# Turning a gathered K cache on VectorE in blocks of 32, with the sample logits as 32-row products in all 16 positions of the array

## The chip, the cores and the metric

The kernel runs on the 8 cores of one Trainium2 chip. Every core runs the same program on its own data; no core waits for another. The time of a run is the device time of the slowest core, in microseconds (us).

## The reference

One decoder layer for two groups of requests that share the weights: a prompt of 1024 tokens, and 8 samples with 8 new tokens each behind a past of 1024 tokens, whose keys and values lie in a paged cache (8 pages of 128 tokens per sample). Cut to its core:

```python
h = rmsnorm(x, norm1_w)
proj = h @ w_in                                   # b_g, c_g, u, q, k, v, gate_conv, gate_att
cu = c_g * u
y_conv = (b_g * causal_conv3(conv_prev, cu)) @ w_proj_conv
z = einsum('bhqd,bhkd->bhqk', q, k) * 64 ** -0.5 + bias   # 8 heads of 64
log_beta = log_sigmoid(z)
log_stay = where(causal, log_beta - z, 0)
log_after = cumsum(log_stay, axis=3, reverse=True) - log_stay
w = where(causal, exp(log_beta + log_after), 0)
o = einsum('bhqk,bhkd->bhqd', w, v)
x = x + (sigmoid(gate_conv) * y_conv + sigmoid(gate_att) * (o @ w_proj_attn)) @ w_out
x = x + square(relu(rmsnorm(x, norm2_w) @ w_up)) @ w_down
y = rmsnorm(x, norm_f_w)
```

For the samples, k and v are the 1024 cached rows, picked by the page table, and the 8 new ones. All data are float32.

## The kernel before

Each core owns one block of 128 prompt tokens and one sample of 8 new tokens (136 columns, `OWN`). Channels lie on partitions, tokens along the free dimension. First all cores compute values and keys of the whole prompt (lines 557 and 644), with operands split into a rounded high part and a remainder. Then comes the attention stage, which this change touches.

**Steps and units.** The attention stage has 11 steps (`STEPS`). A unit is one head of the prompt, or `S`, the sample with all its heads; `UNITS` puts `S` fifth, so its number is 4. In step i TensorE first transposes the finished weights of unit i - 2 (`LAG`), then makes the logits of unit i, then runs two to four products of the input projection as filling (`FILL[i]`; one product is 8 matmuls against 128 columns of weights, `in_chunk`, line 550), with the weighted sums of unit i - 2 behind the first of them. VectorE caps the logits (`cap_logits`), and in the next step scans and subtracts (`finish_weights`); ScalarE takes exponentials and logarithms, copies transposed tiles out of PSUM, and drains some of the products. All orders are written out by hand in program order, one list for each engine, with semaphores between them. An engine runs its list in order, so an instruction that waits holds up all behind it.

**The sample's keys.** GpSimd gathers the 8 pages of the K cache into `kc`, with tokens on partitions and 512 channels along each row. The logits need channels on partitions. TensorE turns every page by four transposes of 128x128 in steps 0 to 2 (`EXTRA_TURNS`, `turn_extra`, line 728), and ScalarE copies each turned page from PSUM into `kct` (line 888). The PSUM banks 2 and 3 are shared with the transposes of weights, in the order of the list `TURNS`. In step 4 `logits` makes the sample's logits of each pair of heads: a block-diagonal `qblk` (128 rows, 32 columns, made by VectorE in step 3, `sample_queries`) against 512 keys at a time, with four pairs in four column groups of the array (line 686), into banks 0 and 1.

**The weight ring.** SyncE loads the weights of the products in groups of two chunks (1 MB each, line 454) into a ring of 12 slots and one early extra. Its waits are in program order, so a load that waits holds up all loads behind it. Slots 1 and 2 (`KC_SLOTS`) lie where `kc` lies. They are first used by groups 8 and 9, that is chunks 16 to 19; so the load of group 8 waits until the last page is turned (`turned`, `LAST_PAGE`, line 444). Chunk 15 is the first product of step 4, chunk 16 the second, chunks 17 to 19 belong to step 5.

Of the kernel before, what the change touches and what calls it, by code (L numbers as in the profile page):

```python
# [119 lines left out]

Y_PARTS = [(0, 4 * OWN), (4 * OWN, KT * OWN)]
# [18 lines left out]
EXTRA_TURNS = {i: [("page", t) for t in ts] for i, ts in ((0, [0, 1]), (1, [2, 3, 4]), (2, [5, 6, 7]))}  # L140
EXTRA_TURNS[unit_no[S] + LAG + 2] = [("sums", S)]

# [8 lines left out]
LAST_PAGE = turn_no["page", N_PAGES - 1]  # L151
# [13 lines left out]
def build_program(n_rows):  # L165
# [21 lines left out]
    with ctx:  # L187
# [32 lines left out]
        m, x1, x1w, sq = (place(n, [P, KT * OWN]) for n in ("m", "x1", "x1w", "sq"))  # L220
# [61 lines left out]
        qblk = place("qblk", [P, NPAIR * QUAD])  # L282
# [18 lines left out]
        sqf = place("sqf", [P, KT * OWN])  # L301
# [31 lines left out]

        def new_tokens(t, x):

            return t[half(x)[0], :].rearrange("p (d n) -> p d n", n=QUAD)[:, :, x * NEW:(x + 1) * NEW]

# [25 lines left out]
        kc_in, vc_in = sem("kc_in"), sem("vc_in")  # L363
# [37 lines left out]
        with nc.Block() as block:  # L401

            @block.sync
            def _(sy):
# [22 lines left out]
                for g in range(N_GROUPS):  # L427
# [14 lines left out]
                    elif s == KC_SLOTS[0]:  # L442

                        sy.wait_ge(turned, LAST_PAGE + 1)
# [18 lines left out]
            def _(pool):  # L463
# [41 lines left out]
                g.memset(qblk[:, :], 0.0).then_inc(qblk_zero, 1)  # L505
                fetch(vc, cache_v, vc_in, V_CACHE_FROM)
# [26 lines left out]
            def _(pe):  # L533
# [126 lines left out]
                def logits(u):  # L660
# [15 lines left out]
                    else:  # L676
                        pe.wait_ge(turn_used, LAST_PAGE + 1)
                        pe.wait_ge(qblk_made, 1)
                        pe.wait_ge(kown_made, NPAIR)
# [4 lines left out]
                        for c in range(2):  # L684
                            for d in range(NPAIR):
                                pe.matmul(ps[pair(d), (Z_BANK + c) * 512:(Z_BANK + c + 1) * 512], tile(qblk, d, QUAD),  # L686
                                          tile(kct, d, PAST, c * 512, (c + 1) * 512), start=True, stop=True)
# [7 lines left out]
                def turn_bank(e):  # L695
                    n = turn_no[e]
                    if n >= 2:
                        pe.wait_ge(turn_used, n - 1)
                    return TURN_BANK + n % 2
# [15 lines left out]
                def turn_extra(e):  # L715
                    t = e[1]
                    if e[0] == "sums":

                        pe.wait_ge(o_made, sum_no[S] + 1)
                        pe.transpose(bank(turn_bank(e), 0, P), sums_s[:, :], ident[:, :]).then_inc(turned, 1)  # L720
                        return
                    if t == 0:
                        pe.wait_ge(kc_in, 16 * N_PAGES)

                        pe.wait_ge(k_out, NPAIR * N_CHUNK)
                    b = turn_bank(e)
                    for d in range(NPAIR):
                        ins = pe.transpose(bank(b, d * P, (d + 1) * P), kc[:, t * DA + d * P:t * DA + (d + 1) * P], ident[:, :])  # L728
                    ins.then_inc(turned, 1)
# [34 lines left out]
                for i in range(STEPS):  # L764
                    if i >= LAG:
                        turn_weights(i - LAG)
                    if i < len(UNITS):
                        logits(i)
                    turns = EXTRA_TURNS.get(i, [])
                    for x, e in enumerate(FILL[i]):  # L770
                        in_chunk(e)
                        if x == 0 and i >= LAG and UNITS[i - LAG] in SUMS:
                            weighted_sums(i - LAG)
# [53 lines left out]
            def _(act):  # L827
# [54 lines left out]
                def turn_out(e):  # L882
# [3 lines left out]
                    if e[0] == "page":  # L886
                        out = kct.rearrange("p (d s) -> p d s", s=PAST)[:, :, e[1] * P:(e[1] + 1) * P]
                        A(out, bank(b).rearrange("p (d s) -> p d s", s=P), ACT.Copy).then_inc(turn_used, 1)
                        return
# [57 lines left out]
                for i in range(STEPS):  # L947
# [16 lines left out]
                    if i == 0:  # L964
                        keys_high(NH - 2)
                        keys_high(NH - 1)
# [409 lines left out]
```

## Time and profile before

| | |
|---|---|
| time, median of 3 runs | 354.28 us (353.42 to 354.54) |
| time of the profiled execution | 354.53 us |
| its span, from the first to the last instruction | 352.7 us (slowest core; others from 351.1) |
| TensorE busy / weight loads | 343.1 us (97%) / 325.1 us (92%) |
| VectorE / ScalarE / GpSimd busy | 161.1 (46%) / 110.2 (31%) / 50.6 (14%) |
| DMA, mean over the span | 210 GB/s |

The time is some 2 us over the span, which lies around the program's own instructions. Busy shares are means over the whole span: VectorE's 46% says nothing of the attention stage. A matmul of plain float32 is two records in the trace, one for each of its passes; a piece of the chain such as "x16" is one product of 8 matmuls.

### The profile page before, as it was taken

Reading aid. Unit: us, or ns where it says so; the run is one execution under the profiler, and the core shown is the slowest. Engines: PE = TensorE matmul, PEld = TensorE weight load, DVE = VectorE, ACT = ScalarE, POOL = GpSimd, SP = SyncE. Lnnn points to the kernel's source line nnn. Section 1 sums busy time; section 2 is a strip of 40 time slices with the busy share of each in tenths; the row PEclk is TensorE's granted clock in tenths of the full one; section 3 lists DMA queues with packets and bytes.
Section 4 is the critical chain, followed back from the end, with each engine's and each line's share of the span. In section 5 each row is a group of like instructions: output and inputs, shape, how many; then the busy total and the mean of one; then the engine's idle time right before and its main releaser. Section 6 shows DMA issues by size and latency. Waiting matters only on the chain.

```text
span 352.7 us, 7122 instructions; the slowest of 8 cores (351.1 to 352.7 us)
## 1 busy us (share of the span) xinstructions
PE 343.1 (97%) x2697; PEld 325.1 (92%) x2697; DVE 161.1 (46%) x273; ACT 110.2 (31%) x205; POOL 50.6 (14%) x59
## 2 busy tenths in 40 slices
PE   7999999999999999999999999999999999999993
PEld 6788876999999999889999999999999999999992
DVE  2699999364244938788663152143333320000001
ACT  3644122022333876356564502311111100010001
POOL 2166617100000436001000001200000000001000
PEclk9999999999999999999999999999999999999997
DMA  7974337700007699999669999999999888700001
GB/s 181 272 246 152 122 119 243 236 0 2 0 0 244 229 253 271 342 315 321 243 195 276 330 308 335 342 334 340 328 346 327 265 301 276 239 2 0 2 0 63
DMA packets 12256, 74.06 MB, mean 210 GB/s; under 512 B 1704, under 2 KB 1720, under 8 KB 5056
## 3 DMA queue, kind: packets, MB, share of 16 engines
q1 hardware_dynamic: 10512, 68.57, 60.0%
q0 software_dynamic: 1568, 4.77, 4.6%
q8 instruction: 22, 0.36, 0.5%
q10 hardware_dynamic: 144, 0.28, 0.2%
q14 instruction: 10, 0.08, 0.1%
HBM read 72.49 MB, written 1.12 MB: 209 GB/s over the span
## 4 chain that ended last, share of the span: by engine, by line
PE 94%; DMA 3%; ACT 1%; issue 1%; DVE 0%; SPq 0%; DVEq 0%; ACTq 0%
PE ps L550 55%; PE ps L644 13%; PE ps L557 11%; PE ps L792 4%; DMA stage<-xw 3%; PE ps L708 2%; PE ps L746 2%; PE ps L674 2%; PE ps L617 1%; PE ps L728 1%; PE ps L608 1%; PE ps L757 1%; PE ps L686 1%; ACT xh L849 0%; PE ps L652 0%
## 5 line engine op out<-in xcount | busy, mean ns | idle before, releaser
L550 PE MATMUL ps<-hm,ring 128*128 128x136 f32 (+1 forms) x512 | 64.2, 280 | 0.0
L550 PEld LDWEIGHTS ps<-hm,ring 128*128 128x128 f32 x512 | 62.1, 189 | 1.4 <-issue 0.7
L550 PE MATMUL ps<-x1w,ring 128*128 128x136 f32 x512 | 59.6, 279 | 0.0
L550 PE MATMUL ps<-f,ring 128*128 128x136 f32 x512 | 59.6, 279 | 0.0
L550 PEld LDWEIGHTS ps<-x1w,ring 128*128 128x128 f32 x512 | 59.5, 190 | 0.0
L550 PEld LDWEIGHTS ps<-f,ring 128*128 128x128 f32 x512 | 59.5, 190 | 0.0
L644 PE MATMUL ps<-xh,wkh 128*128 128x344 f32 x96 | 31.0, 322 | 0.0
L644 PE MATMUL ps<-xh,wkl 128*128 128x344 f32 x96 | 30.7, 319 | 0.0
L644 PE MATMUL ps<-xl,wkh 128*128 128x344 f32 x96 | 30.7, 319 | 0.0
L1265 DVE TENSOR_TENSOR x<-ps,x 128x136 f32<-128x136 f32 x8 | 2.4, 300 | 56.2 <-PE ps L550 56.2
L992 ACT ACTIVATE rt<-ps 128x136 f32<-128x136 f32 x32 | 9.1, 284 | 49.8 <-PE ps L550 49.8
L1174 DVE TENSOR_TENSOR_SCAN sp<-sp 128x1024 f32<-128x1024 f32 (+1 forms) x9 | 20.6, 2289 | 7.7 <-ACT sp L963 7.7
L1244 DVE TENSOR_TENSOR t<-rt,rr 128x136 f32<-128x136 f32 x28 | 8.4, 300 | 30.9 <-ACT rt L992 30.9
L478 POOL TENSOR_TENSOR sqsum<-sqsum,stage 128x1032 f32<-128x1032 f32 x7 | 19.1, 2730 | 22.7 <-ACT stage L834 22.2
L996 ACT ACTIVATE sqf<-x 128x136 f32<-128x136 f32 x8 | 2.5, 316 | 55.3 <-DVE x L1265 55.3
L557 PE MATMUL ps<-wvh,xh 128*128 128x512 f32 x64 | 17.8, 398 | 1.3 <-ACT xh L849 0.7
L530 POOL TENSOR_TENSOR sqf<-sqf 128x136 f32<-128x136 f32 x6 | 2.8, 472 | 108.3 <-ACT sqf L996 108.3
L644 PEld LDWEIGHTS ps<-xh,wkh 128*128 128x128 f32 x96 | 18.0, 188 | 0.1
L871 ACT ACTIVATE kx<-kst 64x1024 fp32r<-64x1024 f32 x8 | 8.5, 1058 | 30.8 <-DVE kst L1119 30.7
L644 PEld LDWEIGHTS ps<-xh,wkl 128*128 128x128 f32 x96 | 18.0, 188 | 0.0
L644 PEld LDWEIGHTS ps<-xl,wkh 128*128 128x128 f32 x96 | 18.0, 188 | 0.0
L557 PE MATMUL ps<-wvl,xh 128*128 128x512 f32 x64 | 17.7, 395 | 0.0
(150 smaller groups left out, 467.6 us busy)
## 6 DMA issues: line engine op xcount, KB each, us to landing
ring<-w SPq DMA_DIRECT2D x56, 1024.0 KB, 10.4
stage<-xw SPq DMA_DIRECT2D x7, 776.0 KB, 5.8
stage<-wk SPq DMA_DIRECT2D x4, 512.0 KB, 3.6
stage<-xw SPq DMA_DIRECT2D x2, 388.0 KB, 4.6
xm_t<-xm SPq DMA_DIRECT2D x1, 552.0 KB, 14.0
cap_t<-cap SPq DMA_DIRECT2D x1, 512.0 KB, 4.9
k<-kown POOLq DMA_DIRECT2D x1, 272.0 KB, 10.1
y<-y_t ACTq DMA_DIRECT2D x1, 272.0 KB, 2.2
```

The costliest lines, as they stand in the source:

```text
L478: g.tensor_tensor(sqsum[:, :], sqsum[:, :], raw(k), ALU.add).then_inc(sum_made, 1)
L550: ins = pe.matmul(acc(e, 0, width), ring[s][:, c * D + k * P:c * D + (k + 1) * P], xs(k), start=first and k == 0, stop=last and k == KT - 1)
L557: return pe.matmul(bank(b), tile(x_, k, ALL, b * P, (b + 1) * P), tile(w_, k, DA), start=start, stop=stop)
L644: ins = pe.matmul(bank(b, 0, CHUNK), tile(w_, k, DA, d * P, (d + 1) * P), tile(x_, k, ALL, c * CHUNK, (c + 1) * CHUNK), start=k == 0 and p ...
L674: ins = pe.matmul(bank(Z_BANK + c), tile(q_, h, P), tile(kx, h, SEQ, c * 512, (c + 1) * 512), start=part == 0, stop=part == 1)
L708: ins = pe.transpose(bank(b, t * P, (t + 1) * P), w[:, (4 * a + t) * P:(4 * a + t + 1) * P], ident[:, :])
L746: ins = pe.matmul(ps[x * HD:(x + 1) * HD, O_BANK * 512:O_BANK * 512 + P], vals[:, at:at + HD], wt[x][:, b * P:(b + 1) * P], start=b == 0, ...
L792: ins = pe.matmul(acc(e, x * OWN, OWN), ring[s][:, at:at + P], tile(src, k, OWN), start=k == 0, stop=k == NCT - 1)
L871: A(kx[r, h * SEQ:(h + 1) * SEQ], kst[h // 2 % 2][r, 0:SEQ], ACT.Copy).then_inc(k_hi, 1)
L992: A(rt[n % 2][:, :], acc(e, 0, OWN), ACT.Relu).then_inc(free(e), 1)
L1174: V.tensor_tensor_scan(rev, rev, rev, 0.0, ALU.add, ALU.bypass).then_inc(suffix_made, 1)
L1244: V.tensor_tensor(t1[:, :], r, rr2[:, :], ALU.mult).then_inc(f_step, 1)
```

## The change

VectorE turns the pages in square blocks of 32: `V.transpose` of 128x512 transposes each 32x32 block where it stands. Block b of a turned page (16 blocks of 32 channels) then has 32 channels along the 32 partitions of each strip, and the keys of that strip along its columns: strip a of the partitions holds keys 32a to 32a + 31 of every page. So the contraction over a head's pair of 128 channels becomes four products of 32 rows, one for each block n, and these run for 4 strips a and 4 pairs d: 64 products of 32 rows x 32 columns against 256 keys, each at its own position (a, d) of the array, with PSUM bank a as the place of strip a. Banks 0 to 3 are all used, two of them the banks of the weight transposes. The queries are laid out anew for that, in `qrow`, by 8 small copies on ScalarE and 8 on VectorE in step 3. `qblk` stays, for the new tokens' keys. Also: GpSimd zeroes `qrow`, VectorE's capping of the sample's logits reads four banks by strip, TensorE makes the sample logits after chunk 15 and not ahead of it, the transposes of unit 3 wait until the sample logits have been capped, and the load of group 8 waits for VectorE's eighth page. `sqf` moves to another place in memory.

```diff
...
+STRIP = 32
+N_STRIP = P // STRIP
+N_BLOCK = DA // STRIP
+
 Y_PARTS = [(0, 4 * OWN), (4 * OWN, KT * OWN)]
...
-EXTRA_TURNS = {i: [("page", t) for t in ts] for i, ts in ((0, [0, 1]), (1, [2, 3, 4]), (2, [5, 6, 7]))}
-EXTRA_TURNS[unit_no[S] + LAG + 2] = [("sums", S)]
+EXTRA_TURNS = {unit_no[S] + LAG + 2: [("sums", S)]}
+
+
+PAGE_STEPS = {0: range(0, 1), 1: range(1, 4), 2: range(4, 6), 3: range(6, 8)}
...
 turn_no = {e: n for n, e in enumerate(TURNS)}
-LAST_PAGE = turn_no["page", N_PAGES - 1]
...
+        def sample_part(n):
+
+            return qf[strip(n), :].rearrange("p (d n) -> p d n", n=OWN)[:, :, P:OWN]
+
+        def row_queries(a, n):
+
+            at = n // 2 * NEW
+            return qrow[strip(a), :].rearrange("p (d b n) -> p d b n", b=N_STRIP, n=STRIP)[:, :, n, at:at + NEW]
+
         def new_tokens(t, x):
...
             return t[half(x)[0], :].rearrange("p (d n) -> p d n", n=QUAD)[:, :, x * NEW:(x + 1) * NEW]
+
+        def strip(q):
+
+            return slice(q * STRIP, (q + 1) * STRIP)
...
-                        sy.wait_ge(turned, LAST_PAGE + 1)
+                        sy.wait_ge(page_turned, N_PAGES)
                     elif s == KCT_SLOTS[0]:
...
                 g.memset(qblk[:, :], 0.0).then_inc(qblk_zero, 1)
+                g.memset(qrow[:, :], 0.0).then_inc(qrow_zero, 1)
                 fetch(vc, cache_v, vc_in, V_CACHE_FROM)
...
                     else:
-                        pe.wait_ge(turn_used, LAST_PAGE + 1)
+                        pe.wait_ge(turn_used, weights_turned(u - LAG))
+                        pe.wait_ge(page_turned, N_PAGES)
                         pe.wait_ge(qblk_made, 1)
+                        pe.wait_ge(qrow_act, 1)
+                        pe.wait_ge(qrow_dve, 1)
                         pe.wait_ge(kown_made, NPAIR)
...
-                        for c in range(2):
-                            for d in range(NPAIR):
-                                pe.matmul(ps[pair(d), (Z_BANK + c) * 512:(Z_BANK + c + 1) * 512], tile(qblk, d, QUAD),
-                                          tile(kct, d, PAST, c * 512, (c + 1) * 512), start=True, stop=True)
+                        for n in range(N_STRIP):
+                            for a in range(N_STRIP):
+                                for d in range(NPAIR):
+                                    b = d * N_STRIP + n
+                                    keys = kct.rearrange("p (t b i) -> p t b i", b=N_BLOCK, i=STRIP)[strip(a), :, b, :]
+                                    pe.matmul(ps[pair(d), (Z_BANK + a) * 512:(Z_BANK + a) * 512 + N_PAGES * STRIP],
+                                              tile(qrow, b, STRIP)[strip(a), :], keys, start=n == 0, stop=n == N_STRIP - 1)
...
                         pe.wait_ge(turn_used, n - 1)
+                    if e[0] == "weights" and e[1] == unit_no[S] + 1 - LAG:
+
+                        pe.wait_ge(z_capped, unit_no[S] + 1)
                     return TURN_BANK + n % 2
...
                 def turn_extra(e):
-                    t = e[1]
-                    if e[0] == "sums":
-
-                        pe.wait_ge(o_made, sum_no[S] + 1)
-                        pe.transpose(bank(turn_bank(e), 0, P), sums_s[:, :], ident[:, :]).then_inc(turned, 1)
-                        return
-                    if t == 0:
-                        pe.wait_ge(kc_in, 16 * N_PAGES)
-
-                        pe.wait_ge(k_out, NPAIR * N_CHUNK)
-                    b = turn_bank(e)
-                    for d in range(NPAIR):
-                        ins = pe.transpose(bank(b, d * P, (d + 1) * P), kc[:, t * DA + d * P:t * DA + (d + 1) * P], ident[:, :])
-                    ins.then_inc(turned, 1)
+                    pe.wait_ge(o_made, sum_no[S] + 1)
+                    pe.transpose(bank(turn_bank(e), 0, P), sums_s[:, :], ident[:, :]).then_inc(turned, 1)
...
                         turn_weights(i - LAG)
-                    if i < len(UNITS):
+                    if i < len(UNITS) and UNITS[i] != S:
                         logits(i)
...
                         in_chunk(e)
+                        if x == 0 and i == unit_no[S]:
+                            logits(i)
                         if x == 0 and i >= LAG and UNITS[i - LAG] in SUMS:
...
                     act.wait_ge(turned, n + 1)
-                    if e[0] == "page":
-                        out = kct.rearrange("p (d s) -> p d s", s=PAST)[:, :, e[1] * P:(e[1] + 1) * P]
-                        A(out, bank(b).rearrange("p (d s) -> p d s", s=P), ACT.Copy).then_inc(turn_used, 1)
-                        return
                     if e[0] == "sums":
...
                         keys_high(NH - 1)
+                    if i == unit_no[S] - 1:
+
+                        act.wait_ge(qrow_zero, 1)
+                        for n in range(N_STRIP // 2):
+                            for a in range(N_STRIP):
+                                ins = A(row_queries(a, n), sample_part(n), ACT.Copy)
+                        ins.then_inc(qrow_act, 1)
                     for x in range(max(len(fill) - 1, len(turns))):
...
                         return
-                    V.tensor_scalar(z_[:, 0:PAST], ps[:, Z_BANK * 512:Z_BANK * 512 + PAST], col(AT_BIAS_S), Z_MAX, ALU.add, ALU.min)
+                    by_strip = ps[:, Z_BANK * 512:(Z_BANK + N_STRIP) * 512].rearrange("p (a s) -> p a s", s=512)[:, :, 0:N_PAGES * STRIP]
+                    V.tensor_scalar(z_[:, 0:PAST].rearrange("p (t a i) -> p a t i", a=N_STRIP, i=STRIP),
+                                    by_strip.rearrange("p a (t i) -> p a t i", i=STRIP), col(AT_BIAS_S), Z_MAX, ALU.add, ALU.min)
                     V.scalar_tensor_tensor(out=z_[:, PAST:ALL], in0=bank(O_BANK, 0, NEW), scalar=col(AT_BIAS_S),
...
                     ins.then_inc(qblk_made, 1)
+
+                    v.wait_ge(qrow_zero, 1)
+                    for n in range(N_STRIP // 2, N_STRIP):
+                        for a in range(N_STRIP):
+                            ins = V.tensor_copy(row_queries(a, n), sample_part(n))
+                    ins.then_inc(qrow_dve, 1)
+
+                def turn_pages(ts):
+
+                    v.wait_ge(kc_in, 16 * N_PAGES)
+                    for t in ts:
+                        V.transpose(tile(kct, t, DA), tile(kc, t, DA)).then_inc(page_turned, 1)
...
                         sample_queries()
+                    if i in PAGE_STEPS:
+                        turn_pages(PAGE_STEPS[i])
                     for e in fill[1:]:
```

**What moves on VectorE.** Step 3 in VectorE's program, from the first conv tile's product (`cu_t`) to the scan of unit 3 (`sp`). Before:

```order
L1151 TENSOR_TENSOR cu_t<-ps,cb_89 128x130 [waits chunk_used,acc_free2,kown_made]
L1152 TENSOR_TENSOR cu_t<-ps,cb_89 128x8
L1134 TENSOR_SCALAR conv<-cu_t,cols_t 128x138 [waits state_made,acc_free0]
L1137 SCALAR_TENSOR_TENSOR conv<-cu_t,cols_t,conv 128x138 [waits conv_step] x2
L1164 COPY ot<-ps 128x128 [waits o_done]
L1201 COPY qblk<-qf 64x8 [waits qblk_zero]
L1201 COPY qblk<-qf 64x8 x7
L1151 TENSOR_TENSOR cu_t<-ps,cb_90 128x130 [waits chunk_used,acc_free1,kown_made]
L1152 TENSOR_TENSOR cu_t<-ps,cb_90 128x8
L1134 TENSOR_SCALAR conv<-cu_t,cols_t 128x138 [waits state_made,acc_free2]
L1137 SCALAR_TENSOR_TENSOR conv<-cu_t,cols_t,conv 128x138 [waits conv_step] x2
L1174 SCALAR_TENSOR_TENSOR sp_106<-sp_106 128x1024 [waits sp_made]
```

After:

```order
L1228 COPY qblk<-qf 64x8 [waits qblk_zero]
L1228 COPY qblk<-qf 64x8 x7
L1234 COPY qrow<-qf 32x4x8 [waits qrow_zero]
L1234 COPY qrow<-qf 32x4x8 x7
L1241 STREAM_TRANSPOSE kct<-kc 128x512 [waits kc_in]
L1241 STREAM_TRANSPOSE kct<-kc 128x512
L1176 TENSOR_TENSOR cu_t<-ps,cb_91 128x130 [waits chunk_used,acc_free1,kown_made]
L1177 TENSOR_TENSOR cu_t<-ps,cb_91 128x8
L1159 TENSOR_SCALAR conv<-cu_t,cols_t 128x138 [waits state_made,acc_free2]
L1162 SCALAR_TENSOR_TENSOR conv<-cu_t,cols_t,conv 128x138 [waits conv_step] x2
L1199 SCALAR_TENSOR_TENSOR sp_108<-sp_108 128x1024 [waits sp_made]
```

Between the copies into `qblk` and the second conv tile stand eight copies into `qrow` and the turns of pages 6 and 7 (`kct<-kc`); the scan of unit 3 stands behind them all.

**What moves on TensorE.** Step 4 and the first instructions of step 5: the second transposes of unit 2's weights (`zc`), the sample logits (`kct`, `kown`), the products of chunks 15 and 16 (`hm`, ring), then the transposes of unit 3. Before:

```order
L708 MATMUL ps<-ident,zc_103 128x128 [waits turn_used]
L708 MATMUL ps<-ident,zc_103 128x128 x3
L686 MATMUL ps<-kct,qblk 32x512 [waits z_capped,turn_used,qblk_made,kown_made]
L686 MATMUL ps<-kct,qblk 32x512 x7
L691 MATMUL ps<-kown,qblk 32x8 [waits o_made]
L691 MATMUL ps<-kown,qblk 32x8 x3
L550 MATMUL ps<-hm,ring_113 128x138 [waits ring_in4,acc_free0]
L550 MATMUL ps<-hm,ring_113 128x138 x7
L550 MATMUL ps<-hm,ring_76 128x138 [waits ring_in1,acc_free1]
L550 MATMUL ps<-hm,ring_76 128x138 x7
L708 MATMUL ps<-ident,zc_104 128x128 [waits w_made,turn_used]
```

After:

```order
L740 MATMUL ps<-ident,zc_105 128x128 [waits turn_used]
L740 MATMUL ps<-ident,zc_105 128x128 x3
L573 MATMUL ps<-hm,ring_115 128x138 [waits ring_in4,acc_free0]
L573 MATMUL ps<-hm,ring_115 128x138 x7
L715 MATMUL ps<-kct,qrow 32x256 [waits z_capped,turn_used,page_turned,qblk_made,qrow_act,qrow_dve,kown_made]
L715 MATMUL ps<-kct,qrow 32x256 x63
L720 MATMUL ps<-kown,qblk 32x8 [waits o_made]
L720 MATMUL ps<-kown,qblk 32x8 x3
L573 MATMUL ps<-hm,ring_77 128x138 [waits ring_in1,acc_free1]
L573 MATMUL ps<-hm,ring_77 128x138 x7
L740 MATMUL ps<-ident,zc_106 128x128 [waits w_made,turn_used,z_capped]
```

The sample logits have moved behind the product of chunk 15 and wait for the pages and for both halves of `qrow`; chunk 16, the next product, waits for the ring slot whose load SyncE holds back until the pages are turned; and unit 3's transposes have a new wait for the capped logits (`z_capped`).

## Rows read from the trace of the kernel before

**Rows 1.** The page: busy time by engine, and the chain that ended last.

```profile
PE 343.1 (97%) x2697; PEld 325.1 (92%) x2697; DVE 161.1 (46%) x273; ACT 110.2 (31%) x205; POOL 50.6 (14%) x59
...
PE 94%; DMA 3%; ACT 1%; issue 1%; DVE 0%; SPq 0%; DVEq 0%; ACTq 0%
```

**Rows 2.** Timeline of VectorE, 112 to 152: start, length, instruction, [idle before <-releaser].

```profile
113.94 2.29 DVE L1174 TENSOR_TENSOR_SCAN sp<-sp 128x1024 f32<-128x1024 f32 x1 [2.97 <-ACT sp L963]
...
126.38 1.28 DVE L1189 SCALAR_TENSOR_TENSOR zc<-ps,cols_t,cap_t 128x1024 f32<-128x1024 f32 x1 [0.68 <-PE ps L674]
132.36 0.28 DVE L1093 TENSOR_TENSOR qxl<-qf,qxh 64x128 fp32r<-64x128 f32 x1 [4.70 <-ACT qxh L919]
...
135.42 2.29 DVE L1174 TENSOR_TENSOR_SCAN sp<-sp 128x1024 f32<-128x1024 f32 x1
...
141.96 1.42 DVE L1201 COPY qblk<-qf 64x8 f32<-64x8 f32 x8
144.77 0.29 DVE L1151 TENSOR_TENSOR cu_t<-ps,cb 128x130 f32<-128x130 f32 x1 [1.40 <-PE ps L550]
...
146.39 2.29 DVE L1174 TENSOR_TENSOR_SCAN sp<-sp 128x1024 f32<-128x1024 f32 x1
...
149.92 1.28 DVE L1192 TENSOR_SCALAR zc<-ps,cols_t 128x1024 f32<-128x1024 f32 x1
```

**Rows 3.** The chain in order of time: start, length, engine and line, records.

```profile
123.32 0.45 PE ps L728 x4
...
124.59 0.63 PE ps L708 x4
...
145.40 1.84 PE ps L686 x15
...
147.29 3.97 PE ps L550 x32
...
151.41 1.06 PE ps L708 x8
...
157.39 3.94 PE ps L550 x32
...
342.58 3.72 PE ps L550 x32
```

**Rows 4.** Timeline of SyncE, 133.1 to 133.8: the issues of groups 8 and 9.

```profile
133.15 0.80 SPq L454 DMA_DIRECT2D ring<-w  x2
```

**Rows 5.** Ring loads by time to landing: groups 8, 2 (alone), 19 (heads three).

```profile
ring<-w SPq DMA_DIRECT2D x1, 1024.0 KB, 11.1
...
ring<-w SPq DMA_DIRECT2D x1, 1024.0 KB, 5.2
...
ring<-w SPq DMA_DIRECT2D x1, 1024.0 KB, 6.8
```

**Rows 6.** Timeline of ScalarE, 127 to 164.

```profile
128.33 1.05 ACT L960 ACTIVATE sp<-zc 128x1024 f32<-128x1024 f32 x1
...
130.44 0.58 ACT L888 ACTIVATE kct<-ps 128x512 f32<-128x512 f32 x1
130.91 0.28 ACT L913 ACTIVATE qf<-ps 128x136 f32<-128x136 f32 x1
...
141.53 1.06 ACT L963 ACTIVATE sp<-sp 128x1024 f32<-128x1024 f32 x1
...
162.83 0.25 ACT L901 ACTIVATE wt_n<-ps 8x128 f32<-8x128 f32 x1
```

**Rows 7.** VectorE by line and shape: count | busy us, mean ns | idle before.

```profile
L1077 DVE TENSOR_SCALAR vals<-vals,rcol 128x512 f32<-128x512 f32 x8 | 3.5, 483 | 0.1
...
L1044 DVE COPY vals<-ps 128x512 f32<-128x512 f32 x4 | 2.5, 681 | 0.0
```

**Rows 8.** Windows at the end: busy by engine, granted clock (PEclk), DMA share, GB/s.

```profile
349.00:351.00 2.00, 0.00 (x0) 0.00 (x0) 1.13 (x2) 0.00 (x0) 0.00 (x0) 0.52 0.27 102
```

**Rows 9.** Timeline of TensorE, 0 to 16: the first records of the run.

```profile
1.41 4.54 PE L562 MATMUL ps<-ones 128*128 128x128 f32 x26 [1.41 <-POOL ones L465]
```

More of the change, by code:

```diff
@@ L219, in build_program @@
         cursor[0] = at_keys
-        m, x1, x1w, sq = (place(n, [P, KT * OWN]) for n in ("m", "x1", "x1w", "sq"))
+        m, x1, x1w = (place(n, [P, KT * OWN]) for n in ("m", "x1", "x1w"))
+        at_sq = cursor[0]
+        sq = place("sq", [P, KT * OWN])
+        cursor[0] = at_sq
+        sqf = place("sqf", [P, KT * OWN])
         f = place("f", [P, NF * OWN])
@@ L281, in build_program @@
         qxl = place("qxl", [P, NH * P], F32R)
-        qblk = place("qblk", [P, NPAIR * QUAD])
+        qblk, qrow = place("qblk", [P, NPAIR * QUAD]), place("qrow", [P, N_BLOCK * STRIP])
         gates = place("gates", [P, 2 * KT * OWN])
@@ L300, in build_program @@
         rf, logf = place("rf", [P, OWN]), place("logf", [P, OWN])
-        sqf = place("sqf", [P, KT * OWN])
         y = place("y_t", [P, KT * OWN])
@@ L362, in build_program @@
         qf_made, q_lo, qblk_zero, qblk_made = (sem(n) for n in ("qf_made", "q_lo", "qblk_zero", "qblk_made"))
-        kc_in, vc_in = sem("kc_in"), sem("vc_in")
+        kc_in, vc_in, page_turned = sem("kc_in"), sem("vc_in"), sem("page_turned")
+        qrow_zero, qrow_act, qrow_dve = (sem(n) for n in ("qrow_zero", "qrow_act", "qrow_dve"))
         chunk_used = sem("chunk_used")
```

## The prediction

> **What bounds the kernel now.** I read the page first: TensorE is busy for 97% of the span, and 94% of the chain that ended last is TensorE's own work [rows 1]. The view of waits gives TensorE few of them, and the chain in order of time shows the attention stage, 108 to 197 us, as one string of its products. So an instruction that TensorE drops there is worth its time, unless something else is then late, and a wait of TensorE put there moves the end by its whole length, since nothing behind it is idle in which to catch up.
>
> Next I asked what stands just behind TensorE in that stage. Between 114 and 152 us VectorE's rows follow each other with two pauses of note, 4.7 us for ScalarE's query copies and 1.4 us for a product [rows 2]. In step 3 it ends the query copies at 141.96 + 1.42 = 143.4, two microseconds before TensorE begins the sample logits at 145.40 [rows 3]. So in this stretch VectorE is almost the bound already, and the change gives it more work.
>
> Last I looked at the weight ring. The ninth load (group 8, chunks 16 and 17) goes into memory that holds the gathered keys, so its issue waits for the last page turn, and is at 133.15 [rows 4]. Chunk 16 is the second product of the piece that begins at 147.29 and lasts 3.97 [rows 3], so it is wanted at 149.3, 16 us after the issue. The landing took 11.1 us [rows 5]. So 5 us were to spare then; with the shorter landing taken below, the pages have to be turned by about 142.4 for chunk 16 to be in time.
>
> **What is removed.** Thirty-two transposes, eight groups of four, 0.45 us each [rows 3]: 3.6 us of TensorE. With them goes a wait of TensorE for ScalarE's copy of a turned page, from 123.32 + 0.45 to 124.59, 0.8 us [rows 3]. ScalarE drops eight copies of 0.6 us; two of them lie among its query copies of step 2, where one holds it for 130.91 - 130.44 = 0.5 [rows 6], so 1.0 for both.
>
> **What VectorE gets.** Eight page turns and eight small copies; no row of before shows either. A turn handles 128x512 floats. Below: the scaling of a 128x512 tile, 3.5 us for eight, 0.44 each [rows 7]. Above: the scan, 2.29 us for 128x1024, so 1.15 [rows 2]. I take the copy of 128x512 from PSUM, 0.68 [rows 7], which moves an element at a time as a turn has to. By the Trainium skill, "Vector Engine (DVE) Microarchitecture Reference", section 3.8, the turning front end sustains one element per cycle per lane; with the 0.96 GHz of "VectorE: DVE Perf Modes", Specifications, that is an estimate of 0.53 us and a start for 512 columns, and by it the sum below would be some 0.5 us lower. No run here shows it yet. The small copies have 32 elements on 32 partitions; the query copies of 64x8, 0.178 us apart (1.42 over 8) [rows 2], are the nearest, so 8 x 0.18 = 1.4 us.
>
> Now the places. Step 0's page falls into the pause ahead of 113.94, 3 us waiting for ScalarE, and costs nothing; with the pause gone it would cost 0.7. Step 1's three pages stand ahead of the second unit's scan, where VectorE had no pause at all, and push it by 3 x 0.68 = 2.04. The next capped logits had 0.68 of slack, waiting for TensorE, and TensorE is now earlier, so they end 1.4 us later, 129.0 in place of 126.38 + 1.28 [rows 2]. ScalarE's exponential of that unit starts 0.8 later than its 128.33, but the two page copies behind it are gone (-1.0): its query copies end about 0.2 earlier than before [rows 6]. Step 2's two pages (1.4) fall into the 4.7 us in which VectorE waits for those query copies; if that wait went, they would cost all of it. So VectorE begins step 3 at 135.42 - 0.2 = 135.2, and its unchanged work there, up to the end of the block-query copies, takes 143.38 - 135.42 = 7.96 [rows 2]: 143.2. The new copies come next, 144.6, then pages 6 and 7: **146.0**.
>
> **Who waits for that.** TensorE first. Its sample logits began at 145.40; less 3.6 and 0.8, and plus the product of chunk 15 that now goes ahead (2.0), it is there at about 143, and waits some 3 us for page 7. Behind it in its queue stands everything. ScalarE's own eight copies (0.25 each by a small one of before, so 2 us behind the logarithm that ended at 142.6 [rows 6]) and its copy of turned weights behind them, which the sample logits now wait for as well, are done by 145.8 or so and are covered by the pages; without the pages they would hold TensorE nearly as long.
>
> The load of group 8 is second, and it is what ends last. It goes out at 146.1 in place of 133.15. The ring's other loads queue behind it in SyncE's program, and several are free to go at once. A load that goes alone into an empty queue lands after 5.2 us; the first of a burst of three took 6.8 [rows 5]. Group 8 heads a burst, so 6.8: 152.9. Chunk 16 then begins 152.9 - 149.3 = **3.6 us later** than before. Group 9 lands at most another 5.2 later, at 158.1, and is wanted by chunk 18, which before came at 157.39 [rows 3], so now at 161; the groups behind it have more room.
>
> **The new products.** Sixty-four of 32x32 with 256 columns take the place of eight of 128x32 with 512. Four of the old ones ran side by side and all took 1.84 us [rows 3]. If all sixteen places run side by side, the columns come to the same 1.8 us; if only four do, four times that, 7.4. I take 2, nearest to the row of this very product. Between 146.1 and 152.9 there are 6.8 us of cover, so it costs nothing at any value up to that; with the load on time it would cost what it has over 1.84.
>
> **New waits behind.** The transposes of unit 3 now wait until VectorE has capped the sample logits, as these fill the transposes' banks. VectorE ends page 7 at 146.0, then the second conv tile (1.6), scan and subtraction (3.5), the cap (1.4, of which 1.28 is its long part) [rows 2]: 152.6. TensorE ends chunk 16 only at 154.9, so this wait is covered, but it is next: with group 8 on time TensorE would still stand until 152.6 where before it went on at 151.41. Before, TensorE lost 0.15 there (from 147.29 + 3.97) and 0.2 in stretched transposes (eight in 1.06 where 2 x 0.45 is usual) [rows 3]; that is gone: -0.3. GpSimd's extra fill of 128x512 lies in 6.5 us of its idle time and costs nothing.
>
> So far +3.6 - 0.3 = **+3.3 us**.
>
> **The clock.** The granted clock reads 1.00 all through, until the end: TensorE ends its last pieces at 342.58 + 3.72 = 346.3 [rows 3] and has almost nothing to do after them, and in 349 to 351 the clock is down to 0.52, the lower level, 1.2 GHz [rows 8]. With the change TensorE stands for about 3 us, works for 2, and stands for nearly 5, longer than the stand at the end had lasted before the fall. By the Trainium skill, "TensorE: Matmul & The Clock Gate", Part 1, the throttled clock is the default and activity releases it; the trace's last rows agree. Price: the first 26 records of the run, from a cold start, took 4.54 us [rows 9]; at the pace of those last pieces, 32 records in 3.72 us, they would take 3.0. So **+1.5 us**, with bounds 0 (no fall) and 3 (slow twice as long, which no row excludes). I take 1.5, as the stand is longer than the one with a fall.
>
> The sum is +4.8 on the profiled execution's 354.53, that is 359.3; its time is 0.25 above the median of the runs, 354.28, so **359.0**.
>
> **The rivals.** *The clock stays up* (0.24): all as above without 1.5, 357.6. For it: the sample logits lie in the middle of the stand. *Shorter turns and a shorter landing* (0.08, about the same): turns at 0.44 and the load landing after 5.2. Then the second unit's cap is 0.6 late, query copies 0.9 early, pages end at 144.6, chunk 16 begins at 149.9, and unit 3's transposes at 151.9: +0.3, or 354.6. *The wait for group 8 does not arise* (0.12, faster): VectorE would have to end page 7 before about 142.4, 3.6 us earlier than I make it; then 3.6 and 0.8 come off, 349.9, and only step 5's wait could take some back: 350.0. What speaks against is that VectorE ended its old work ahead of these pages at 143.4, later than that, with no new work at all; what speaks for it is that ScalarE and TensorE both run earlier in step 2. *The new products don't overlap fully*: four at a time, 7.4 us (0.05), goes past the cover by 0.6, 359.6; one at a time (0.03) is 128 records of 0.22 (3.72 over 32, for 136 columns, scaled to 256), 28 us, of which 21 show: 379.
>
> **How the numbers follow.** The likeliest, 0.48, is the wait for the load with the fall of the clock: 359.0; its own range is 357 to 361. The upper bounds of the turns (1.15) put page 7 at 148.3 and the end at 361.4. Range 354.6 to 361.6; outside are the faster case, some of the even one, and the serial products. A difference under 0.3%, 1.1 us, can't be told from no change. Slower: 0.48 + 0.24 + 0.05 + 0.03 = 0.80; same 0.08; faster 0.12.
>
> **What would show it.** In the profile after: VectorE's turns at 0.6 to 0.7 each, the last ending near 146; TensorE idle before the 32-row products with VectorE's turn as the releaser; SyncE's ninth ring load issued right after it; TensorE idle again before the next product of chunk 16, with the load of the ring as the releaser, until about 153; the clock below 1.00 from there; and all later work shifted alike. I am wrong if page 7 ends before 143, if that load was issued earlier, or if TensorE doesn't wait for a ring load at all.

## The result, and the profile after the change

The change makes the kernel slower: 359.44 us (median of 4 runs) against 354.41 us beside it; ratio 1.0147, 95% interval 1.0132 to 1.0163, so 5.2 us by the ratio. 359.0 was predicted. Runs in which the chip held one die back are in the medians but not in the ratios, here and below.

The profiled execution took 359.64; its slowest core is core 5, with a span of 358.1. First the busy times and the chain, which answer to [rows 1], and the waits of TensorE and of SyncE's queue (us in all, times, longest):

```profile
PE 342.9 (96%) x2777; PEld 325.9 (91%) x2777; DVE 167.6 (47%) x289; ACT 108.1 (30%) x205; POOL 48.9 (14%) x60
...
PE 72%; DVE 10%; DMA 7%; issue 6%; ACT 2%; POOL 1%; DVEq 0%; SPq 0%; ACTq 0%; POOLq 0%
```

```profile
SPq L466 <- DVE kct L1241: 18.4, 1, 18.4
...
PE ps L573 <- DMA ring<-w: 3.7, 1, 3.7
...
PE ps L715 <- DVE kct L1241: 2.5, 1, 2.5
```

TensorE is as busy as before, yet its share of the chain has gone from 94% to 72%. From 110.7 to 145.1 the chain runs through VectorE and ScalarE, whose work the turns stand among; it leaves VectorE with the last turn and comes back to TensorE through the load:

```profile
144.38 0.68 DVE kct L1241
145.12 6.83 DMA ring<-w
...
152.25 4.02 PE ps L573 x16
```

Two waits of TensorE are new, 2.5 us for a page turn (L1241) ahead of the 32-row products (L715) and 3.7 us for the ring ahead of chunk 16. SyncE's queue stands 18.4 us for the same turns. VectorE, as in [rows 2]:

```profile
121.43 1.88 DVE L1241 STREAM_TRANSPOSE kct<-kc 128x512 f32<-128x512 f32 x3
...
134.25 2.29 DVE L1199 TENSOR_TENSOR_SCAN sp<-sp 128x1024 f32<-128x1024 f32 x1
...
142.23 1.48 DVE L1234 COPY qrow<-qf 32x32 f32<-32x32 f32 x8
143.75 1.30 DVE L1241 STREAM_TRANSPOSE kct<-kc 128x512 f32<-128x512 f32 x2
...
151.28 0.22 DVE L1220 SCALAR_TENSOR_TENSOR zc<-ps,cols_t 128x8 f32<-128x8 f32 x1
```

Page 7 ends at 145.05. SyncE's next row, which answers to [rows 4], begins right behind it, and TensorE's rows answer to the end of [rows 3]:

```profile
145.12 4.78 SPq L476 DMA_DIRECT2D ring<-w  x7
```

```profile
145.62 2.75 PE L715 MATMUL ps<-kct,qrow 32*32 32x256 f32 x128 [2.51 <-DVE kct L1241]
148.30 0.25 PE L720 MATMUL ps<-kown,qblk 128*32 128x8 f32 x8
152.25 4.02 PE L573 MATMUL ps<-hm,ring 128*128 128x138 f32 x16 [3.71 <-DMA ring<-w]
156.06 1.92 PE L740 MATMUL ps<-ident,zc 128*128 128x128 f32 x8
...
158.81 1.46 PE L573 MATMUL ps<-hm,ring 128*128 128x138 f32 x11
```

The load lands at 151.96, 6.84 us after its issue, and chunk 16 starts 0.3 us later. It takes 4.02 us where the same 16 records take 2.05 at full clock (141.06 in the same trace), and the eight transposes take 1.92 in place of 1.04. The granted clock (PEclk, behind the busy times) shows why: it falls while TensorE stands, and comes back at 158.

```profile
146.00:150.00 4.00, 2.54 (x135) 1.68 (x103) 3.79 (x4) 0.00 (x0) 0.00 (x0) 1.00 0.59 201
150.00:152.00 2.00, 0.00 (x0) 0.00 (x0) 1.50 (x3) 1.59 (x3) 0.00 (x0) 0.79 0.99 266
152.00:154.00 2.00, 1.75 (x8) 1.78 (x9) 0.00 (x0) 1.77 (x2) 0.00 (x0) 0.50 1.04 283
...
158.00:160.00 2.00, 2.00 (x15) 1.83 (x15) 2.00 (x2) 0.60 (x1) 0.00 (x0) 1.00 1.00 303
```

The eight cores do not agree on this stretch. The load took 6.8 to 7.1 us on cores 0, 3, 5 and 6 and 4.8 to 5.1 on the others. Each of the pairs 0 and 1, 2 and 3, 4 and 5, 6 and 7 has one core of either kind, and the shorter landing is that of the core with the earlier issue in its trace (core 1 at 144.36 before core 0 at 144.68; core 4 at 144.31 before core 5 at 145.12). From the first logits to the start of unit 3's transposes core 4 needs 44.6 us, core 3 48.7; before, all eight needed 43.0. All the rest of the program takes 307.8 to 309.6 us, before 308.1 to 309.7. A run's time is that of its slowest core, so of a landing that varies it takes the long end.

### The profile page after: what moved, and what is told of

It reads as the page before. It is cut to its first block, busy times and chain, and to the rows that moved or that the text cites. A ratio compares the mean times of both kernels' runs of the same rounds, so it can differ in the third digit from the quotient of the medians.

```text
span 358.1 us, 7292 instructions; the slowest of 8 cores (352.4 to 358.1 us)
## 1 busy us (share of the span) xinstructions
PE 342.9 (96%) x2777; PEld 325.9 (91%) x2777; DVE 167.6 (47%) x289; ACT 108.1 (30%) x205; POOL 48.9 (14%) x60
## 4 chain that ended last, share of the span: by engine, by line
PE 72%; DVE 10%; DMA 7%; issue 6%; ACT 2%; POOL 1%; DVEq 0%; SPq 0%; ACTq 0%; POOLq 0%
PE ps L573 48%; PE ps L667 13%; DMA stage<-xw 4%; PE ps L814 4%; DMA ring<-w 2%; DVE sp L1199 2%; PE ps L740 2%; DVE wvh L1036 2%; PE ps L766 2%; DMA stage<-wk 1%; PE ps L697 1%; DVE xl L1049 1%; PE ps L640 1%; DVE zc L1214 1%; DVE kct L1241 1%
## 5 line engine op out<-in xcount | busy, mean ns | idle before, releaser
L573 PE MATMUL ps<-hm,ring 128*128 128x136 f32 (+1 forms) x512 | 65.3, 285 | 3.9 <-DMA ring<-w 3.7
L573 PEld LDWEIGHTS ps<-hm,ring 128*128 128x128 f32 x512 | 63.5, 194 | 5.5 <-issue 4.8
```

The source lines that it names most:

```text
L573: ins = pe.matmul(acc(e, 0, width), ring[s][:, c * D + k * P:c * D + (k + 1) * P], xs(k), start=first and k == 0, stop=last and k == KT - 1)
```

## The experiments

The theory is the prediction's: three prices in one chain, the late load, the clock that falls in the stand, and behind both VectorE's added work. The rivals are that the products themselves, or the turns alone, hold TensorE. All kernels but the third start from the changed one.

**Pages 4 to 7 turned at step 2**, none at step 3.

```diff
-PAGE_STEPS = {0: range(0, 1), 1: range(1, 4), 2: range(4, 6), 3: range(6, 8)}
+PAGE_STEPS = {0: range(0, 1), 1: range(1, 4), 2: range(4, 8)}
```

> Pages 6 and 7 are turned in step 2 with pages 4 and 5, nothing else is changed. Theory (the load): the load of group 8 goes out near 131 us instead of 145, chunk 16 finds its weights, the granted clock stays 1.00 until the end, and what is left is a stand of 2 us before the 32-row products, now for ScalarE's copies, and a late cap of the sample logits: 353.5 to 355. Rival (the products): the 64 products of 32 rows are what costs; then the time stays at 358 to 360. Rival (VectorE's work): the eight turns and the copies delay VectorE wherever they stand; then 357 or more.

Measured: 354.4, ratio 1.0003 (0.9991 to 1.0015). The load leaves near 131, is there in time, and the whole loss is gone, with the 32-row products and every turn still in the program. No gain is left either: TensorE waits 2.1 us for ScalarE's eviction of weights (its copy of turned weights out of PSUM), which stands behind ScalarE's query copies. Core 1:

```profile
145.25 2.74 PE L715 MATMUL ps<-kct,qrow 32*32 32x256 f32 x128 [2.08 <-ACT wt L924]
```

The granted clock did not stay at 1.00, as had been expected: it falls to 0.50 behind this stand on cores 0, 2, 5, 6 and 7. From the first logits to unit 3's transposes these need 43.8 to 43.9 us, the other three 42.9, so on five cores some 0.9 us of this run's time is still the clock's.

**The load of other memory first.** Group 8 goes into slot 0, where nothing has to be turned; groups 9 and 10 go into the two slots under the keys.

```diff
-SLOT_ORDER += [*KC_SLOTS, 0, 3, 4]
+SLOT_ORDER += [0, *KC_SLOTS, 3, 4]
```

> The pages stay in step 3; group 8 is loaded into ring slot 0, which is free early, and groups 9 and 10 into the two slots under the gathered keys. So the load of chunk 16 alone is taken off the page turns. Theory (the load): TensorE still stands 2.5 us for page 7, doesn't stand for a ring load, stands a little for the capped sample logits (VectorE caps them at 151.5 as now), and the clock mostly stays at 1.00: 354.5 to 356.5. Rivals (the products, VectorE's work): 358 to 360, as in the changed kernel.

Measured: 354.92, ratio 1.0023 (1.0009 to 1.0037). The turns stay late here and TensorE still waits 2.5 us for them; only the load is early. That alone gives back all but 0.8 us. Behind chunk 16 TensorE now waits for the capped sample logits (`zc`). Core 1:

```profile
145.62 2.75 PE L715 MATMUL ps<-kct,qrow 32*32 32x256 f32 x128 [2.52 <-DVE kct L1241]
...
148.48 2.15 PE L573 MATMUL ps<-hm,ring 128*128 128x138 f32 x16
151.68 1.06 PE L740 MATMUL ps<-ident,zc 128*128 128x128 f32 x8 [1.05 <-DVE zc L1220]
```

The clock falls on five of the eight cores here too, but that wait hides it: they need 44.2 to 44.3 us up to unit 3's transposes, the other three 44.1.

**The kernel before, with the load held back.** Its SyncE waits until unit 2's weights are turned, at the start of step 4, in place of the last page.

```diff
-                        sy.wait_ge(turned, LAST_PAGE + 1)
+                        sy.wait_ge(turned, weights_turned(unit_no[S] - LAG))
```

> The kernel before, with the load of group 8 alone held back until unit 2's weights are transposed (145.4 us instead of 133.2). No page turn on VectorE, no 32-row products, no copies. Theory (the load): it lands 5 to 7 us later, at 150.3 to 152.5, TensorE stands 1 to 3 us ahead of chunk 16, and the end moves by that: 355.4 to 357.5, up to 1.5 more where the clock falls; it should not fall everywhere, as the stand is a single one. Rivals (the products, VectorE's work): a late load is covered, 354.4, no change.

Measured: ratio 1.0199 (1.0132 to 1.0267), 359.2 to 363.2: more than expected. The profile splits by core:

```profile
core 0: 352.1 us, clock 0.997
...
core 2: 352.3 us, clock 0.997
core 3: 357.4 us, clock 0.991
core 4: 357.5 us, clock 0.991
```

On cores 0, 2, 5 and 6 the load landed 4.7 to 4.9 us after its issue; TensorE waits 1.1 to 1.2 us for it, and the spans, 352.1 to 352.4, are no longer than before (351.1 to 352.7). On the other four it took 7.0 to 7.9, TensorE waits 3.4 to 4.2, and three of these also lost clock. So a late load alone, with no turn and no new product, makes this kernel slower by as much as the change does; why the longest run took 363.2 is open.

**TensorE kept at work, first try.** Idle products of 128x128, 6 ahead of the sample logits and 12 behind them.

```diff
+                            keep_busy(FILL[i][1], 6)
                             logits(i)
+                            keep_busy(FILL[i][1], 12)
```

> The changed kernel, and while TensorE would stand it multiplies ones by ones into a bank that the next product overwrites: 6 products before the 32-row products, 12 behind them (0.22 us each, 1.3 and 2.6 us). Theory (the load and the clock): the granted clock stays at 1.00 through 145 to 158, the wait for the ring load shrinks to what the 12 leave of it, and the 2 to 3 us that the slowest cores lose to the lower level come back: 356 to 357.5. If the clock costs nothing: 359 to 360, no change against the changed kernel; if the added products stand in the way: more.

Measured: 359.81, ratio 1.0145 (1.0117 to 1.0173). A miss, and no verdict on the clock, which stayed up on seven of eight cores. Core 2:

```profile
152.47 1.89 PE L573 MATMUL ps<-hm,ring 128*128 128x138 f32 x14 [1.30 <-DMA ring<-w]
155.52 0.40 PE L573 MATMUL ps<-hm,ring 128*128 128x138 f32 x2 [1.17 <-issue]
```

Chunk 16 runs at full speed but stops after 14 of its 16 records, for nothing that a semaphore explains. On that core a packet of 16 KB of TensorE's instructions travels from 152.6 to 154.0, and the engine goes on 1.5 us later; the other cores stop at the same place, for 0.4 to 2.4 us, and go on 1.2 to 1.6 us after such a packet. That fits the 36 added records having moved the edge of a block of code into chunk 16.

**TensorE kept at work, second try.** Four idle products of 512 columns, 8 records in place of 36.

```diff
+                            keep_busy(FILL[i][1], 2)
                             logits(i)
+                            keep_busy(FILL[i][1], 2)
```

> The changed kernel with four idle products of 512 columns (identity by the new keys and their padding, into a bank that is free), two ahead of the 32-row products and two behind them, so that TensorE's gaps are partly filled with 8 records in place of the 36 of the run with 18 small ones, where TensorE's next block of code came late inside chunk 16. Theory, that the late load costs about 3.7 us and the half clock 2.8 us more on the slowest cores: with the clock kept, 356.5 to 357.2; where the gaps that are left still let the clock fall, 358.5 to 359.8 and the clock in the profile shows it. Rival, that the clock costs next to nothing and the load's wait is all: 359 to 360 with a clock that is kept.

Measured: 357.47, ratio 1.0107 (1.0092 to 1.0122), a little above what was expected with the clock kept, and with the load as late as in the change. Core 2, the slowest of the profile:

```profile
148.20 1.98 PE L789 MATMUL ps<-kown,ident 128*128 128x512 f32 x4
152.03 2.12 PE L573 MATMUL ps<-hm,ring 128*128 128x138 f32 x16 [1.85 <-DMA ring<-w]
154.00 1.03 PE L740 MATMUL ps<-ident,zc 128*128 128x128 f32 x8
```

```profile
150.00:154.00 4.00, 2.15 (x18) 2.00 (x18) 1.16 (x2) 3.29 (x4) 0.00 (x0) 1.00 1.01 291
```

The clock reads 1.00 through the wait that is left, on all eight cores; chunk 16 takes 2.12 and the transposes 1.03. The difference in ratio to the change, 0.0040, is 1.4 us: the clock's part (by the ends of the two intervals, 0.4 to 2.5). What is left, 3.8 us, is the load and VectorE's work behind it.

**The products made twice.**

```diff
-                        for n in range(N_STRIP):
+                        for n in [*range(N_STRIP), *range(N_STRIP)]:
```

> The changed kernel with its 64 32-row products made twice (128 instructions more at TensorE; the sample logits come out doubled, so the output is no longer the reference's). In the changed kernel the products took 2.68 us on the slowest core, from 145.6 to 148.3, and the load of group 8 landed at 152.0. Theory that the load's landing decides and the products are covered: the second set ends near 151.0, still ahead of the landing on the cores that are slowest, so within 1 us of the changed kernel, 358.5 to 360.5. Rival, the products stand on the path: 2.7 us more, 361.8 to 362.5. What would stand outside both: a TensorE kept at 2.4 GHz for longer by the second set, which would give back up to 2.8 us (356.7).

The second set starts the sums anew, so the output stays as it was, other than written there. Measured: 364.46, ratio 1.0297 (1.0281 to 1.0312), above both. Core 6, the slowest:

```profile
145.31 3.98 PE L715 MATMUL ps<-kct,qrow 32*32 32x256 f32 x189 [2.51 <-DVE kct L1241]
154.73 2.77 PE L715 MATMUL ps<-kct,qrow 32*32 32x256 f32 x67 [5.44 <-issue]
...
157.66 4.05 PE L573 MATMUL ps<-hm,ring 128*128 128x138 f32 x16
```

The load was there at 151.5; TensorE was not. It stood for 5.4 us with nothing to wait for but its own instructions, whose only packet in that stretch moves in the window 152 to 154:

```profile
q8 instruction: 1, 0.02, 3.0%
```

All eight cores stop after the same 189 records, for 2.2 to 5.7 us, and go on 1.1 to 1.5 us after such a packet has arrived. So this run tells about code, not about the cover of the products. That cover stands in the trace of the change itself, where they end 3.7 us before the load is there.

**The load of group 8 released by its own four pages**, that of group 9 by all eight.

```diff
-                    elif s == KC_SLOTS[0]:
+                    elif s in KC_SLOTS:
...
-                        sy.wait_ge(page_turned, N_PAGES)
+                        sy.wait_ge(page_turned, N_PAGES * (KC_SLOTS.index(s) + 1) // len(KC_SLOTS))
```

> The changed kernel, whose load of group 8 now waits for the four pages that lay in its own slot, and that of group 9 for all eight; the turns stay where the change put them. Pages 0 to 3 are turned by 123.3, so the load of group 8 leaves near 131, when the loads ahead of it have left, and lands near 141; group 9 leaves at 145.1 and is wanted at some 155. Theory, that the late load is the price and nothing in the products themselves: 354.5 to 355.8, as where the slots were swapped (354.9). Rival, that group 9 is then the late one: it lands after 155 and 356 to 358 are left.

Measured: 355.17, ratio 1.0031 (0.9985 to 1.0076), a wide interval. As with the swapped memory: the turns are where the change put them, and the loss is gone but for some 1.1 us, which the interval does not tell from none. Two of the ten runs took 357.1 and 358.2; no profile shows why.

**All turns in VectorE's pauses.**

```diff
+PAGE_STEPS = {0: range(0, 3), 2: range(3, 8)}
```

> The changed kernel with pages 0 to 2 turned at step 0 and 3 to 7 at step 2, in VectorE's two pauses, none at step 3 and none ahead of step 1's scan. Against the run with pages 4 to 7 at step 2 (354.4) this takes only step 1's turns out of the way, which no wait of TensorE showed as late. Theory, that what then holds TensorE are the query copies of ScalarE ahead of its weight eviction (2.1 us of wait): the same as that run, 353.8 to 354.8. Rival, that turns at step 1 still push the chain of step 3: 352 to 353.5.

Measured: 352.02, ratio 0.9945 (0.9929 to 0.9960). The rival held. Counted from the first logits, VectorE's scan of step 3 starts 1.8 us earlier than with pages 4 to 7 alone moved (24.9 us against 26.7, core 1 of each), though no wait of TensorE had named the three pages of step 1. The clock stays up on all eight cores. The stand for ScalarE's eviction shrinks from 2.1 us to 1.2 (core 7):

```profile
143.92 2.75 PE L715 MATMUL ps<-kct,qrow 32*32 32x256 f32 x128 [1.16 <-ACT wt L924]
```

**The query copies on GpSimd as well**, ahead of its gathers of the V pages.

```diff
+                for n in range(N_STRIP):
+                    for a in range(N_STRIP):
+                        ins = g.tensor_copy(row_queries(a, n), sample_part(n))
...
                 fetch(vc, cache_v, vc_in, V_CACHE_FROM)
```

> The run before this one (pages turned at steps 0 and 2), and all 16 copies that put the queries into blocks on GpSimd ahead of its gathers of the V pages, none on ScalarE or VectorE. ScalarE's eviction then no longer stands behind 1.9 us of copies nor VectorE's scan of step 3 behind 1.5 us. Theory, that these copies are what is left of the change's price: TensorE's wait of 2.1 us ahead of the products goes, the fourth unit's weights turn some 1.8 us earlier, 352.2 to 353.2, faster than both kernels. Rival, that GpSimd's copies delay the V pages or that the capped sample logits, VectorE's, are next in line: 353.8 to 354.6, no change.

Measured: 359.94, ratio 1.0166 (1.0148 to 1.0184), far above both. Core 1, GpSimd and then TensorE:

```profile
130.81 7.19 POOL L534 COPY qrow<-qf 32x32 f32<-32x32 f32 x16 [20.18 <-ACT qf L938]
```

```profile
166.28 1.08 PE L784 MATMUL ps<-vc,wt_s 128*32 128x128 f32 x16 [4.64 <-DMA vc<-cache_v,rows]
```

The copies take 0.45 us each there, and the gathers behind them start at 138.8, in the change at 114.3 on this core; TensorE then waits 4.6 us for a V page. Cores 0 to 3 wait 1.5 to 5.2 us for it. Cores 4 to 7, among them the slowest, do not wait for it at all: their 32-row products end 7 to 10 us after they begin (core 4: 142.6 to 152.5) in place of 2.75, with stops and slow stretches for which the trace names no cause. So what set this run's time stays open. Copies behind the gathers, which would have to wait until those have landed, weren't tried.

**The query copies in ScalarE's pause.** All 16 stand ahead of its exponential of step 3, none on VectorE; the turns as two runs before.

```diff
+                    if i == unit_no[S] - 1:
+                        act.wait_ge(qf_made, NPAIR)
+                        for n in range(N_STRIP):
+                            for a in range(N_STRIP):
+                                ins = A(row_queries(a, n), sample_part(n), ACT.Copy)
                     if 1 <= i <= len(UNITS):
                         weights(i - 1)
```

> The run with all turns in VectorE's pauses (352.0), and all 16 query copies on ScalarE ahead of its exponential of step 3, where it was idle for 3.8 us, none on VectorE. By its own 8 copies (1.89 us) the 16 take 3.8 us, so they just fit. Theory, that in that run TensorE's 1.2 us of wait for ScalarE's weight eviction, and the scan of step 3 behind VectorE's 1.5 us of copies, are what is left to gain: the fourth unit's weights turn 1.4 us earlier, 350.3 to 351.2. Rival, that TensorE's code comes late for the products when they start earlier, as in the run with the copies on GpSimd: 353 or more, with waits of TensorE that no semaphore explains.

Measured: 350.98 (350.40 to 351.38 in 6 runs), ratio 0.9896 (0.9875 to 0.9918): faster than both kernels. TensorE's rows of core 7, the slowest:

```profile
140.75 2.05 PE L573 MATMUL ps<-hm,ring 128*128 128x138 f32 x16
142.73 2.75 PE L714 MATMUL ps<-kct,qrow 32*32 32x256 f32 x128
145.42 0.25 PE L719 MATMUL ps<-kown,qblk 128*32 128x8 f32 x8
145.60 2.15 PE L573 MATMUL ps<-hm,ring 128*128 128x138 f32 x16
```

No wait is left between them on any core. Of the rival there is little: on cores 1, 3 and 5 TensorE stands 0.2 to 0.7 us for no semaphore, behind chunk 17.

## Why the prediction came out as it did

By its own steps:

- **What is removed (3.6 and 0.8 us of TensorE).** Real, and hidden in the change. With the new work in pauses the kernel is 3.7 us faster than before by the ratio; of the 4.4 the new products take back 0.8 (2.68 in place of 1.84).
- **The turns (0.68 each).** A turn alone lasts 0.70 and three take 1.88, so in a row each takes 0.60. The estimate from the Trainium skill, "Vector Engine (DVE) Microarchitecture Reference", section 3.8, 0.53 and a start, leaves 0.07 for the start in a row and 0.17 alone: the trace agrees with that page, and 0.68 was too long for turns in a row. The small copies take 1.48 (1.4 was taken).
- **Page 7 at 146.0.** It ends at 145.05. This core began its first logits at 107.59 where the profiled one of before began at 108.41, so 0.82 has to be added: 145.9. In the same way chunk 16, at 152.25, is at 153.07, 0.2 later than predicted. The places forecast on the way (129.0, 135.2, 143.2, 144.6) came at 128.8, 135.1, 143.0 and 144.5 by the same count.
- **TensorE's wait for page 7 (some 3 us).** 2.5. ScalarE "would hold TensorE nearly as long": 2.1 where the pages were early.
- **Landing 6.8.** 6.84 on this core, but not for the reason given, that the load heads a burst: it heads the same burst of seven on the four cores where it lands in 4.8 to 5.1. The size goes by core, one of each pair. It held because the slowest core decides, and that is luck.
- **The sum without the clock (+3.3).** The kernel with the clock kept loses 3.8. The load's lateness alone is that less the loss of the two kernels with the load early, 0.8 and 1.1: 2.7 to 3.0.
- **The next wait in line (the capped sample logits).** With the load early TensorE should stand until 152.6 and go on 1.2 us later than before; unit 3's transposes come 1.1 later there, and the two kernels lose 0.8 and 1.1.
- **The clock (+1.5).** It falls where it was said to. Timed, 1.4. The profiled core alone lost (4.02 - 2.05) + (1.92 - 1.04) = 2.9, so the term was too small for that execution by 1.4. What brought its end near was mostly the earlier start, 0.82, which the sum on one core could not hold: luck again. The rows from 150 to 160 read 0.50 behind the stand and 1.00 again from 158. By the Trainium skill, "TensorE: Matmul & The Clock Gate", Part 1, the throttled clock is the default and activity releases it; these rows agree.
- **The products (2 us, covered).** 2.68 from 145.62 to 148.30, against 1.84 for sixteen places side by side and 7.4 for four: by the prediction's own scale, an estimate, some eleven work at once (16 x 1.84 / 2.68). What holds the records at 21 ns apart is not shown. They were covered; "at any value up to that", 6.8, was not shown by the run that doubled them.
- **The rival in which the load's wait doesn't arise (350.0).** This failed. With the load on time and the rest of the new work left ahead of the logits the kernel takes 354.4 to 355.2, not 350: 4 to 5 us had been put on the wait for the load that lay on VectorE's chain and ScalarE's copies. The step that failed is the one that let "only step 5's wait" take some back; step 1's turns (2.1 us from the run with pages 4 to 7 at step 2 to that in pauses) and the query copies (1.7 more by the last run) were each worth as much as the clock. As the load was late, the forecast did not depend on it.

In order, from the change: the clock 1.4, the load 2.7 to 3.0, pages 6 and 7 in step 3 0.7 to 1.0, step 1's turns 2.1, the copies 1.7; together about 8.9, from 5.2 above the kernel before to 3.7 below it. The 2.1 holds some of the clock: on cores where it stayed up in both runs the stretch up to unit 3's transposes went from 42.9 to 41.1, which is 1.8.

## What to carry to other kernels

When work moves to an engine that runs just behind the bound, look up what frees its inputs' memory: here the price was a transfer that waited for the last read, and one changed line of order took it away. Put added work into pauses that the timeline shows; work ahead of a serial chain shifts the chain's end even where no wait names it. A hundred small instructions have a transport of their own: an engine can end up waiting for its code.

## What had not been expected of the hardware

The same load into the same memory lands in two sizes, 4.8 to 5.1 us or 6.8 to 7.1, by core, in one execution. The changed kernel, the kernel before with its load held back, the second try at keeping TensorE at work and the doubled products have sixteen pairs of cores (0 and 1, 2 and 3, and so on); in all sixteen one core lands in 4.7 to 5.4 and the other in 6.6 to 7.9, and the shorter is that of the earlier issue, each counted from the core's own first instruction. In the first try two of four pairs do so and two don't. Why is not tested. The clock fell at different times too: from 144.9 on core 6, in its first stand, from 146.5 on core 1, while its 32-row products ran, and from 151.2 on core 5. TensorE ran out of instructions behind 189 short records (21 ns each) and stood 5.4 us. GpSimd took 0.45 us for a copy of 32x32 that took 0.18 us on VectorE and 0.24 on ScalarE.
